# Key and value products of the first layer in plain float32, from a float32 copy of the turned input

**Profile.** The page is one execution under the profiler, slowest core; times in us unless marked ns, Lnnn a source line. Parts: engine busy times, 40 slices in busy tenths (PEclk is TensorE's granted clock), DMA queues, the critical chain, the costliest instruction groups (busy, mean ns, idle before and its releaser), DMA issues.

```text
span 1207.5 us, 20705 instructions
## 1 busy us (share of the span) xinstructions
PE 1176.3 (97%) x9388; PEld 622.2 (52%) x9388; DVE 387.9 (32%) x679; ACT 244.3 (20%) x361; POOL 18.2 (2%) x28
## 2 busy tenths in 40 slices
PE   9999999999999999999999999999999899999986
PEld 7879888889877433334333333434433243333322
DVE  5977666667775302001102102100210110021012
ACT  6675434354554010000010000001000000100001
POOL 3000000000010000000000000000000000000000
PEclk9999999999999999999999999999999899999998
DMA  9745655575319999999999999999999999999995
GB/s 307 260 129 195 197 188 157 169 232 183 115 62 396 434 416 405 384 431 430 431 429 430 428 429 431 428 430 432 428 430 426 435 429 428 430 431 428 432 421 214
DMA packets 62344, 419.27 MB, mean 347 GB/s; under 512 B 2966, under 2 KB 37120, under 8 KB 49584
## 3 DMA queue, kind: packets, MB, share of 16 engines
q1 hardware_dynamic: 61776, 417.17, 84.9%
q10 hardware_dynamic: 272, 0.57, 0.1%
q0 software_dynamic: 208, 0.20, 0.1%
HBM read 416.86 MB, written 1.06 MB: 346 GB/s over the span
## 4 chain that ended last, share of the span: by engine, by line
PE 78%; DMA 16%; issue 2%; DVE 2%; ACT 1%; POOL 0%; POOLq 0%; SPq 0%; DVEq 0%
PE bank L1893 77%; DMA slot<-in_moe_w_gate 7%; DMA slot<-in_moe_w_up 6%; DMA slot<-in_moe_w_down 3%; ACT free_later L1123 1%; PE bank L1936 0%; PE bank L2133 0%; POOL split_area L995 0%; DVE split_area L763 0%; DVE qT L1867 0%; DVE split_area L1378 0%; DVE free_later L1479 0%; PE bank L2342 0%; DVE qT L1334 0%; ACT free_later L1134 0%
## 5 line engine op out<-in xcount | busy, mean ns | idle before, releaser
L1893 PE MATMUL bank<-slot,swa_area 128*32 128x448 f32 x5120 | 488.5, 541 | 12.3 <-DMA slot<-in_moe_w_up 8.2
L1893 PEld LDWEIGHTS bank<-slot,swa_area 128*32 128x32 f32 x5120 | 177.3, 110 | 316.3 <-issue 302.0
L1893 PE MATMUL bank<-split_area 128*128 128x512 f32 (+1 forms) x1848 | 330.9, 339 | 1.1 <-DVE split_area L1378 0.8
L1893 PEld LDWEIGHTS bank<-split_area 128*128 128x128 f32 x1848 | 283.4, 189 | 42.5 <-issue 4.1
L1893 PE MATMUL bank<-slot,misc 128*64 128x512 f32 (+2 forms) x1360 | 251.4, 596 | 4.3 <-DMA slot<-in_moe_w_down 4.1
L1893 PEld LDWEIGHTS bank<-slot,misc 128*64 128x64 f32 (+1 forms) x1360 | 76.6, 128 | 171.8 <-issue 169.3
L763 DVE TENSOR_TENSOR split_area<-raw_area,split_area 128x2048 fp32r<-128x2048 f32 (+1 forms) x56 | 122.6, 2193 | 47.0 <-ACT split_area L741 47.0
L741 ACT CAST split_area<-raw_area 128x2048 fp32r<-128x2048 f32 (+1 forms) x59 | 107.9, 1836 | 71.9 <-PE bank L1893 69.8
L1778 DVE COPY next_slots<-bank 96x3 f32<-96x3 f32 x8 | 1.3, 157 | 319.6 <-PE bank L1893 319.6
L1786 DVE SCALAR_TENSOR_TENSOR misc<-bank,slot_sum,misc 128x448 f32<-128x448 f32 x40 | 26.7, 667 | 196.2 <-issue 160.4
L1255 ACT ACTIVATE misc<-bank 128x448 f32<-128x448 f32 x40 | 21.8, 545 | 224.8 <-PE bank L1893 224.8
(11 more groups left out here) (188 smaller groups left out, 396.3 us busy)
## 6 DMA issues: line engine op xcount, KB each, us to landing
slot<-in_moe_w_gate SPq DMA_DIRECT2D x32, 3584.0 KB, 34.2
slot<-in_moe_w_up SPq DMA_DIRECT2D x32, 3584.0 KB, 33.0
slot<-in_moe_w_down SPq DMA_DIRECT2D x28, 3584.0 KB, 35.3
slot<-in_moe_w_down SPq DMA_DIRECT2D x7, 1792.0 KB, 38.6
raw_area<-in_sb_w_qkv SPq DMA_DIRECT2D x12, 1024.0 KB, 5.3
raw_area<-in_ffn_w_down SPq DMA_DIRECT2D x11, 1024.0 KB, 4.9
raw_area<-in_ffn_w_gate SPq DMA_DIRECT2D x10, 1024.0 KB, 5.4
raw_area<-in_ffn_w_up SPq DMA_DIRECT2D x10, 1024.0 KB, 5.4
```

The lines of the kernel that those rows point to most:

```text
L1893: return nc.tensor.matmul(out, lhsT, rhs, start=start, stop=stop, **kw)
```

**Old kernel.**

| | before |
|---|---|
| time, median of 3 runs | 1209.98 us (1209.63 to 1210.66) |
| span of the profiled execution | 1207.5 us |
| TensorE matmul busy | 1176.3 us, 97% |
| VectorE busy | 387.9 us, 32% |
| ScalarE busy | 244.3 us, 20% |
| HBM | 347 GB/s over the span |
| chain that ended last | TensorE 78%, DMA 16%, VectorE 2%, ScalarE 1% |

**Computes.**

```python
h = rms_norm(x, attn_norm[0])                # (1, 256, 1024)
qkv = h @ w_qkv + b_qkv                      # w_qkv (1024, 1280)
q, k, v = jnp.split(qkv, [16 * 64, (16 + 2) * 64], axis=-1)
# k and v together: 256 columns of w_qkv
```

**Modification.** Keys and values are computed with one plain float32 matmul for each tile, 16 in all, with the weights as they were loaded; there were 48 with the split parts. Units 0 and 1 are no longer split, so the counts of splits begin at unit 2 (`splits_to`). The turned input times the gain is first written in float32 (`turned_x`, by VectorE for banks 0 and 2, by ScalarE for banks 1 and 3; it lies in the place that hidden values of the FFN take later), and the banks come free then. The high parts are copied and the low parts subtracted from it, while TensorE works on keys and values; the first group of queries waits for the low parts two tiles at a time. The two filler matmuls are gone. Raw places 0 and 1 are loaded again when keys and values are done.

```diff
--- before.py
+++ after.py
@@ -534,6 +534,8 @@
         inT_high, inT_low = inT[:, 0, :, :], inT[:, 1, :, :]
         hid = split_area[:, split_size + input_size:]
         hid_high, hid_low = hid[:, 0:2 * HALF], hid[:, 2 * HALF:4 * HALF]
+        turned_x = late_area[:, split_size + input_size:split_size + input_size + DT * SEQ].rearrange(
+            "p (t s) -> p t s", t=DT)
 
 
         first_rows = gain_row[0:2 * DT, HALF + SEQ:HALF + SEQ + P]
@@ -645,6 +647,7 @@
         router_cleared = sem("router_cleared")
         gain_loaded = sem("gain_loaded")
         input_high_ready = sem("input_high_ready")
+        first_low_ready = sem("first_low_ready")
         f_high_ready = sem("f_high_ready")
         f_low_ready = sem("f_low_ready")
         ones_set = sem("ones_set")
@@ -732,6 +735,10 @@
             for n in range(2):
                 narrow[AT[("ffn", kind, FFN_BLOCKS - 1)] + n] = FFN - (FFN_BLOCKS - 1) * HALF
 
+        def splits_to(n):
+
+            return n + 1 - AT["q0"]
+
         def make_high(act, n):
             r = n % RAW
             act.wait_ge(raw_full[r], 16 * (n // RAW + 1))
@@ -752,19 +759,19 @@
 
             r, c = n % RAW, narrow.get(n, HALF)
             for part, made, signal in ((0, half_high, half_low), (1, high_done, low_done)):
-                dve.wait_ge(made, halves if part == 0 else n + 1)
+                dve.wait_ge(made, halves if part == 0 else splits_to(n))
                 tiles = slice(part * HALF_T // 2, (part + 1) * HALF_T // 2)
                 nc.vector.tensor_tensor(low[n % SPLIT][:, tiles, 0:c], raw[r][:, tiles, 0:c],
                                         high[n % SPLIT][:, tiles, 0:c].bitcast(F32), ALU.subtract).then_inc(signal, 1)
 
         def make_low(dve, n):
-            dve.wait_ge(high_done, n + 1)
+            dve.wait_ge(high_done, splits_to(n))
             c = narrow.get(n, HALF)
             nc.vector.tensor_tensor(low[n % SPLIT][:, :, 0:c], raw[n % RAW][:, :, 0:c],
                                     high[n % SPLIT][:, :, 0:c].bitcast(F32), ALU.subtract).then_inc(low_done, 1)
 
         def make_low_half(dve, n, part):
-            dve.wait_ge(high_done, n + 1)
+            dve.wait_ge(high_done, splits_to(n))
             tiles = slice(part * HALF_T // 2, (part + 1) * HALF_T // 2)
             ins = nc.vector.tensor_tensor(low[n % SPLIT][:, tiles, :], raw[n % RAW][:, tiles, :],
                                           high[n % SPLIT][:, tiles, :].bitcast(F32), ALU.subtract)
@@ -822,8 +829,10 @@
 
             def load(n, dst, src):
 
-                if n >= RAW:
-                    sp.wait_ge(low_done, n - RAW + 1)
+                if n - RAW >= AT["q0"]:
+                    sp.wait_ge(low_done, splits_to(n - RAW))
+                elif n >= RAW:
+                    full(sp, ("kv", 0))
                 sp.dma_start(dst, src).then_inc(raw_full[n % RAW], 16)
 
             def row_half(n, w, k, c0, c1):
@@ -887,7 +896,7 @@
 
                 if n < AREA_SLOTS:
                     last = -(-(n + 1) * SLOT // unit_size)
-                    sp.wait_ge(low_done, N_MOE - RAW + last)
+                    sp.wait_ge(low_done, splits_to(N_MOE - RAW + last - 1))
                 elif n < AREA_SLOTS + 2:
                     full(sp, ("oT1", 0))
                     full(sp, ("oT1", FT // 2 - 1))
@@ -1082,12 +1091,16 @@
             for dh in range(DH):
                 squares(0, dh, True)
             taken(act, "gain columns")
-            gained_part_high("hT0", 1, gains[0])
-            make_high_halves(act, AT["kv0"])
-            gained_part_high("hT0", 2, gains[0])
-            highs[0] = 1
-            split_to(1)
-            gained_part_high("hT0", 3, gains[0])
+            for j in (1, 3):
+                b = full(act, ("hT0", j))
+                for t in (2 * j, 2 * j + 1):
+                    ins = nc.scalar.activation(turned_x[:, t, :], b[:, t % 2 * SEQ:(t % 2 + 1) * SEQ], ACT.Identity,
+                                               scale=gains[0][:, t:t + 1])
+                freed(ins, ("hT0", j))
+            for j in range(4):
+                taken(act, ("hT0", j))
+                part = slice(2 * j, 2 * j + 2)
+                nc.scalar.copy(inT_high[:, part, :], turned_x[:, part, :]).then_inc(input_high_ready, 1)
             b = full(act, "bias rows")
             freed(nc.scalar.copy(bias_rows, b[0:H, 0:2 * WINDOW]), "bias rows")
             make_high_halves(act, AT["q0"])
@@ -1421,21 +1434,20 @@
             b = full(dve, "gain columns")
             freed(V.tensor_copy(first_columns[:, :], b[:, 0:2 * DT]), "gain columns")
             taken(dve, "gain columns")
-            b = full(dve, ("hT0", 0))
-            for t in range(2):
-                steps.mark(V.tensor_scalar(inT_high[:, t, :], b[:, t * SEQ:(t + 1) * SEQ], gains[0][:, t:t + 1], None, ALU.mult))
-            steps.settle()
-            for t in range(2):
-                ins = V.scalar_tensor_tensor(inT_low[:, t, :], b[:, t * SEQ:(t + 1) * SEQ], gains[0][:, t:t + 1],
-                                             inT_high[:, t, :].bitcast(F32), ALU.mult, ALU.subtract)
-            freed(ins, ("hT0", 0))
-            make_low_halves(dve, AT["kv0"], 1)
-            lows[0] = 1
-            gained_part_low("hT0", 1, gains[0])
-            gained_part_low("hT0", 2, gains[0])
-            split_to(1)
-            gained_part_low("hT0", 3, gains[0])
-            make_low_halves(dve, AT["q0"], 2)
+            for j in (0, 2):
+                b = full(dve, ("hT0", j))
+                for t in (2 * j, 2 * j + 1):
+                    ins = V.tensor_scalar(turned_x[:, t, :], b[:, t % 2 * SEQ:(t % 2 + 1) * SEQ], gains[0][:, t:t + 1],
+                                          None, ALU.mult)
+                freed(ins, ("hT0", j))
+            for j in range(4):
+                taken(dve, ("hT0", j))
+                inputs[0] += 1
+                dve.wait_ge(input_high_ready, inputs[0])
+                part = slice(2 * j, 2 * j + 2)
+                V.tensor_tensor(inT_low[:, part, :], turned_x[:, part, :], inT_high[:, part, :].bitcast(F32),
+                                ALU.subtract).then_inc(first_low_ready, 1)
+            make_low_halves(dve, AT["q0"], 1)
             lows[0] = AT["q0"] + 1
             dve.wait_ge(ident_set, 1)
             row_scales(0)
@@ -1894,7 +1906,7 @@
 
             def unit(n):
 
-                pe.wait_ge(low_done, n + 1)
+                pe.wait_ge(low_done, splits_to(n))
                 return high[n % SPLIT], low[n % SPLIT]
 
             def used_up(ins, n):
@@ -2038,8 +2050,6 @@
                 pe.wait_ge(x_loaded[tb], 16)
                 for t in range(DT):
                     turned("hT0", tb, t)
-            arrive("hT0")
-            keep_clock(("R", 0), 2)
             pe.wait_ge(ones_set, 2)
 
             def rows_of_bias():
@@ -2053,20 +2063,17 @@
                 filled(nc.tensor.transpose(b[:, 0:OTHERS], other_rows, ident[0:OTHERS, 0:OTHERS]), "columns")
 
             for k in range(2):
-                if k == 0:
-                    pe.wait_ge(half_low, 1)
-                    w = high[AT["kv0"] % SPLIT], low[AT["kv0"] % SPLIT]
-                else:
-                    w = unit(AT["kv0"] + k)
+                w = raw[AT["kv0"] + k]
+                pe.wait_ge(raw_full[AT["kv0"] + k], 16)
                 b = begin(pe, ("kv", 0)) if k == 0 else bank[:, USES[("kv", 0)][0], :]
                 n = 2 * KV * HD
                 for tb in range(TB):
                     for t in range(HALF_T):
-                        if (k, tb, t) == (0, 0, HALF_T // 2):
-                            unit(AT["kv0"])
-                        ins = product(b[:, tb * n:(tb + 1) * n], inputs(HALF_T * k + t, tokens(tb)),
-                                      (w[0][:, t, 0:n], w[1][:, t, 0:n]), k == 0 and tb == 0 and t == 0,
-                                      k == 1 and t == HALF_T - 1, skip_group_check=True)
+                        tile = HALF_T * k + t
+                        if tb == 0 and t % 2 == 0:
+                            taken(pe, ("hT0", tile // 2))
+                        ins = mm(b[:, tb * n:(tb + 1) * n], turned_x[:, tile, tokens(tb)], w[:, t, 0:n],
+                                 k == 0 and tb == 0 and t == 0, k == 1 and t == HALF_T - 1, skip_group_check=True)
                     if k == 0 and tb == 0:
                         rows_of_bias()
                 if k == 1:
@@ -2091,7 +2098,7 @@
 
                 n = AT["q0"] + g
                 if g == 0:
-                    pe.wait_ge(half_low, 2)
+                    pe.wait_ge(half_low, 1)
                     w = high[n % SPLIT], low[n % SPLIT]
                 else:
                     w = unit(n)
@@ -2102,6 +2109,8 @@
                     for t in range(DT):
                         if (g, s, t) == (0, 0, HALF_T):
                             unit(n)
+                        if (g, s) == (0, 0) and t % 2 == 0:
```

(1 more changed line is left out.)

**Predicted.** Where the change acts, TensorE and what feeds it were taken to set the pace. Queries starting at about 15.8 instead of 16.9 us, 1.1 us earlier, carried to the end, gave 1208.9 us, between 1206.9 and 1211.0 us.

**Effect.** About level: a run takes 0.21% more time than it did.

| | before | after |
|---|---|---|
| time, median of 22 runs each | 1210.18 us | 1213.35 us |
| ratio after to before, 95% interval | | 1.0021 (1.0014 to 1.0028) |
| span of the profiled execution | 1207.5 us | 1214.0 us |
| TensorE matmul busy | 1176.3 us | 1178.2 us |
| HBM over the span | 346 GB/s | 344 GB/s |

The account below looks back on a forecast made before the run.

Parts of the forecast that it names:

- The first plain matmul can start at about 8.1 us, sixteen take 7.1 us.: Keys and values: with 0.6 us of bias rows, queries start at about 15.8 us, 1.1 us earlier.
- The split parts should be there by then.: Start of the queries, about 15.8 us: split parts ready, since ScalarE and VectorE no longer split the first two units.
- TensorE has hardly a gap, so the 1.1 us should pass down the chain.: After the queries start: TensorE hardly idles, so the whole 1.1 us gain passes to later work.
- The gain should reach the end.: Experts' stretch, DMA engines busy 0.99: loads start as places come free, so earlier too; gain about 0.09% of the time.
- The way to the other side: Keys and values: plain matmuls cost 0.60 us each, ending at about 18.3 us; kernel near 1211.3 us. No separate chance given.

**Why the prediction was wrong.**

The forecast was 1208.9 us, 1.1 us faster, with at most 1211.0 us. The measured time is 0.21% or 2.5 us above the kernel before.

**The main cause of the outcome.** The change takes 40 instructions out of TensorE's stream. TensorE's instructions are loaded in pieces of 256, and the gather for the second expert's rows (128 small matmuls with a weight load each, 256 instructions that run in 1.97 us) now stands almost exactly on one piece: the next had not landed when the 254th was through, and TensorE stood still for 2.78 us near 484 us. With 40 idle instructions (waits long satisfied) put back in the FFN, far from the changed code, the stall was gone and the kernel took 1.0000 (0.9992 to 1.0009) of the time before; with 256 put in, the stall returned (2.49 us, ratio 1.0011). The kernel before, with 216 idle instructions and nothing else changed, had the same stall at the same pair (1.45 us, ratio 1.0014), and with 256 it had none (1.0002). With 4 put into the changed kernel the break moved by exactly 4 instructions (ratio 1.0016), and with 20 there was no stall (1.0003).

That this shift of 40 makes the slowdown is shown; its size is known roughly. Single profiles gave stalls of 1.45 to 2.78 us, two of them followed by 1.7 us of lower clock, and the three padded kernels with a stall took 1.3, 1.7 and 1.9 us more than the kernel before. Their intervals (0.2 to 3.3 us in all) overlap that of the changed kernel (1.7 to 3.4 us), so these runs do not tell whether its 2.5 us are more than theirs.

**"The first plain matmul can start at about 8.1 us, sixteen take 7.1 us."** Right within the noise. They started at 7.47 us, when their weights had landed, and took 1.97 + 5.45 = 7.4 us. The chain of steps held: the queries began 1.9 us earlier, 1.2 us if the earlier landing of x in that execution (0.7 us) is taken off, against 1.1 us forecast.

**"The split parts should be there by then."** Right: the queries followed the last plain matmul without an idle row.

**"TensorE has hardly a gap, so the 1.1 us should pass down the chain."** This step failed. VectorE's first addition of the bias waits for the mask, whose 1 MB is read back from HBM. The change issued that read 2.3 us earlier (16.17 against 18.50 us), but it landed at 24.5 us in both kernels, 8.35 us after its issue against 5.9 us. The addition began at 28.13 against 28.81 us, 0.68 us earlier in this pair of profiles. Counted from ScalarE's first square of x (4.42 against 4.78 us), TensorE's only idle time near 67 us ended after 62.8 us in all five profiles of the changed program, padded or not, and after 63.1 to 63.2 us in all three of the program before. By that count 0.3 us were won, where 1.1 us was forecast. Counted from the start of the span it ended at 67.3 us in the unpadded changed kernel, at 67.8 to 68.1 us in the four padded ones and at 67.9 to 68.0 us in the three before, because x landed later in the four (first square at 5.07 to 5.26 us against 4.78 to 4.83); whether that is chance is not shown, so 0.3 us is the most that the runs support. The time of the kernel with 40 idle instructions put back, known to 0.1%, is too coarse to show it.

Even the 0.3 us did not come down the path of the forecast. Counted from the same square, GpSimd's masking began 0.3 to 0.6 us later than before (20.1 to 20.4 us against 19.8). But its first two passes, which the addition waits for, took 3.3 to 3.6 us against 4.2. The rows, before and then after:

```profile
25.54 2.28 DVE L763 TENSOR_TENSOR split_area<-raw_area,split_area 128x2048 fp32r<-128x2048 f32 x1
25.61 3.16 POOL L977 TENSOR_SCALAR_AFFINE_SELECT free_later<-free_later 128x1024 f32<-128x1024 f32 x1
28.81 1.95 DVE L1479 TENSOR_TENSOR free_later<-bank,free_later 128x512 f32<-128x512 f32 x4 [0.99 <-POOL free_later L977]
```

```profile
23.81 2.28 DVE L770 TENSOR_TENSOR split_area<-raw_area,split_area 128x2048 fp32r<-128x2048 f32 x1
27.01 1.09 POOL L986 TENSOR_SCALAR_AFFINE_SELECT free_later<-free_later 128x1024 f32<-128x1024 f32 x1
```

The pass that runs beside VectorE's subtraction of 2.28 us took 3.16 us before and 2.38 us after (24.67 us), where the subtraction had begun earlier and less of it lay beside the pass; the other pass took 1.09 us in both. That one slows the other is argued from these rows.

That the gain might end at the mask could be read before: the waits of VectorE in the profile before have this row,

```profile
DVE free_later L1479 <- POOL free_later L977: 1.0, 1, 1.0
```

so the mask was already later than the scores by 1.0 us, and an earlier TensorE helps only as far as the mask comes earlier too. After the change the wait is 2.0 us:

```profile
DVE free_later L1491 <- POOL free_later L986: 2.0, 1, 2.0
```

The read was slower because it now meets other loads, as far as the DMA engines' share shows it (the last two columns are that share and GB/s; before, then after):

```profile
19.00:19.75 0.75, 0.75 (x8) 0.75 (x8) 0.00 (x0) 0.45 (x1) 0.00 (x0) 1.00 0.00 1
```

```profile
16.20:19.50 3.30, 3.30 (x30) 3.30 (x30) 1.03 (x3) 1.54 (x1) 0.00 (x0) 1.00 1.12 323
```

Before, the weights had landed and the engines stood empty soon after the read's issue; after, a unit of 1 MB was landing until 19.5 us. No run tested it.

**"The gain should reach the end."** This step failed as well. What little was won did pass through the FFN and the second layer unchanged, up to the stall. But the sum put the loading of instructions at nothing, though the change altered their number ahead of nearly 800 us of experts. This missing term, a stall of 2.78 us in the profile and all of the 0.21% by the run with 40 instructions put back, has the larger part in the miss.

**The way to the other side** (each plain matmul at 0.60 us, as when one stands alone, given as 1211.3 us; 18.3 less 16.9 us on 1209.98 makes 1211.4) did not happen: they took 0.46 us each.

The Trainium skill, in "Runtime: NRT & Kernel Launch", section "Instruction fetch mechanics", says that instruction fetch is hidden because instructions are dispatched more slowly than pieces are filled. By that rule the change would have ended where the kernel with 40 idle instructions put back did, at 1.0000 of the time before. Here it holds for most pieces and fails for one: 256 instructions went by in 1.97 us, 7.7 ns each. The measurement decides. The Trainium skill, in "Advanced Engine Details and Errata", section "ISA Cache", says that the cache holds only two lines of 256 instructions; that fits a stall at the very end of a piece, but no run here counts the lines.

The rows also say why this piece alone stalls. Counted in steps of 256 from the break, in all eight profiles, the packet of the next piece starts 1.2 us (median; half of some 400 lie between 0.8 and 1.6 us) after the first instruction of a piece in the experts' stretch. It takes about 0.9 us, and in the four stalls TensorE went on 1.3 to 1.6 us after it had landed. That makes an estimate of 3.4 to 3.7 us from entering a piece to having the next. The gather's piece lasted 2.4 to 2.8 us up to the break. Where there was no stall, the piece with most of the gather lasted 3.3 us (20 instructions more, with its packet 0.6 us after the piece's start) or 4.0 us, and every other piece of that stretch lasted over 10 us.

What stays open is why the packet came later than usual in three of the stalls, and earlier than usual without one. In the kernels with the stall it started 1.5 to 2.8 us after the gather had begun, and with 20 instructions more it started 0.7 us before. Whether the request waits behind the 3.5 MB loads of weights or is made late in such a burst was not told apart.

**What to carry to other kernels.**

A change that alters the number of instructions of an engine moves every later piece of its code; look behind it for the run of some 256 instructions that takes the least time, and at the packets of the instruction queue beside it. When an unexplained "issue" gap of a few microseconds appears far from the changed code, pad the stream with idle instructions, by the missing number and by a whole piece as control, before judging the change. And when time is taken off one engine, look at what its next consumer also waits for: a wait of 1.0 us on another path says that the gain may end there, unless that path becomes faster too.

**What the runs showed of the hardware.**

- TensorE stood still for 1.45 to 2.78 us when a run of 256 instructions that takes 1.97 us coincided with a piece; 20 instructions more ahead of it removed all of it. Its length differs between executions of nearly the same program (2.78, 2.49, 2.06 and 1.45 us in four profiles).
- After the stalls of 2.78 and 2.06 us the granted clock fell to its lower level for 3.4 us; after those of 2.49 and 1.45 us it did not. It fell near 394 us, behind the idle times of routing (0.62 and 0.84 us), in four of the eight profiles, one of them of the program before, and not in the other four with the same idle times. Single executions spread over 4.6 us after (1211.1 to 1215.7) and 5.9 us before (1209.1 to 1214.9), and the difference of two profiles, 6.5 us here, is no measure of a change of 2.5 us.
- Sixteen plain float32 matmuls of 256 columns took 7.4 us, for the work of 48 with split parts at 0.123 us each, 5.9 us.
